# Two transformer-like blocks on eight cores: where operands lie, and when own weights are loaded

## The edit

Five things. The left operands of the output products get a fifth slot, and the second one moves, into the half of the area `TURNED` that is free then, so that own blocks can be put at `XS + 16 K` sooner. The own blocks 2, 3 and 4 are issued after earlier events (after the product `M2`, after the last weight split, and right after `M7`), and the places of all own blocks are dealt anew. The split of the last `w_out` block moves ahead of that of `M3`. Score-weighted x1 and the sums of the scores become split float32r products, which need x1 and the scores as high and low parts; the bias row of v is loaded once and not four times. Block 3 of the weights goes into the raw buffer that block 2 leaves free, without waiting for block 1.

```diff
-    YLH, YLL = ([at(f"y_left{i}_{s}", [P, 4, 256], XS + 8 * K1 * i + o, f32r) for i in range(4)]
+    YLH, YLL = ([at(f"y_left{i}_{s}", [P, 4, 256], home + o, f32r)
+                 for i, home in enumerate((XS, XS + 16 * K1, XS + 8 * K1, TURNED + 16 * K1, TURNED + 24 * K1))]
...
+    X1H = at("x1_hi", [P, TT, D], TURNED + 16 * K1, f32r)
+    X1L = at("x1_lo", [P, TT, D], A, f32r)
+    SCORES_H = at("scores_t_hi", [P, TT, H * OWN], A + 56 * K1, f32r)
+    SCORES_L = at("scores_t_lo", [P, TT, H * OWN], A + 71 * K1, f32r)
...
-            return VM_RAW if n == first["vm"] else RAW[n % 2]
+            return VM_RAW if n == first["vm"] else RAW[(n + (n > 2)) % 2]
...
-        WO_LEFT_SLOT = (0, 1, 2, 3, 0, 1, 2, 1, 2)
+        WO_LEFT_SLOT = (0, 1, 2, 3, 0, 4, 2, 4, 2)
...
-        place_of = [9, 8, 0, 1, 3, 2, 4, 9]
+        place_of = [9, 8, 4, 0, 1, 3, 2, 9]
...
-        place_of += [5, 0, 1, 3, 2]
+        place_of += [5, 4, 0, 1, 3]
...
-        place_of += [6, 7, 4, 9, 5, 0]
+        place_of += [6, 2, 9, 5, 4]
...
-        place_of += [(10, 1, 3, 2, 6, 7, 4, 9, 5, 0)[(i - LAST_PLACE) % 10] for i in range(LAST_PLACE, len(streams))]
+        place_of += [(7, 10, 0, 1, 3, 6, 2, 9, 5, 4)[(i - LAST_PLACE) % 10] for i in range(LAST_PLACE, len(streams))]
...
-                pe.wait_ge(own_scores, 1)
-                for i in range(2): drained(pe, ("past", i))
+                pe.wait_ge(scores_lo, 1)
+                pe.wait_ge(x1_rows_lo, TT)
...
-                        last = pe.matmul(dst[:, r], RES[:, j, tile_of(c)], PT[:, j, :], start=j == 0, stop=j == TT - 1)
+                        last = three(dst[:, r], X1H[:, j, tile_of(c)], X1L[:, j, tile_of(c)], SCORES_H[:, j, :], SCORES_L[:, j, :],
+                                     j == 0, j == TT - 1)
...
-                    last = pe.matmul(dst[32 * j:32 * j + 32, 0:H * OWN], ONES[:, 0:32], PT[:, j, :], start=True, stop=True)
+                    pe.matmul(dst[0:1, 0:H * OWN], ONE[:, :], SCORES_H[:, j, :], start=j == 0, stop=False)
+                    last = pe.matmul(dst[0:1, 0:H * OWN], ONE[:, :], SCORES_L[:, j, :], start=False, stop=j == TT - 1)
...
                 wo_left_hi(4, M1)
+                split(WO + 3)
                 wo_split(M3, M2)
...
-                split(WO + 3)
...
+            act.wait_ge(x1_done, TT)
+            for j in range(TT):
+                act.activation(X1H[:, j, :], RES[:, j, :], ACT.Copy).then_inc(x1_rows_hi, 1)
...
+            act.wait_ge(own_scores, 1)
+            for i in range(2): drained(act, ("past", i))
+            act.activation(SCORES_H[:, :, :], PT[:, :, :], ACT.Copy).then_inc(scores_hi, 1)
...
+            def x1_rows_lower(j):
+
+                dve.wait_ge(x1_rows_hi, j + 1)
+                lower(X1L[:, j, :], RES[:, j, :], X1H[:, j, :]).then_inc(x1_rows_lo, 1)
+
+            for j in range(TT - 1): x1_rows_lower(j)
...
+            dve.wait_ge(scores_hi, 1)
+            lower(SCORES_L[:, :, :], PT[:, :, :], SCORES_H[:, :, :]).then_inc(scores_lo, 1)
+            x1_rows_lower(TT - 1)
...
-            for j in range(TT):
-                pool.dma_start(V_BIAS[32 * j:32 * j + 1, :, :], a["bias_rows"][2 * B_V:2 * B_V + 2, :].unsqueeze(0)).then_inc(v_bias_in, 16)
+            pool.dma_start(V_BIAS[:, :, :], a["bias_rows"][2 * B_V:2 * B_V + 2, :].unsqueeze(0)).then_inc(v_bias_in, 16)
...
-                if n > 2 and n != 4:
-                    sp.wait_ge(w_lo, more + (n - 1))
+                if n > 3:
+                    sp.wait_ge(w_lo, n - 2 if n == 4 else n - 1)
...
+            sp.wait_ge(*wo_done[M2])
+            load_own(2)
             sp.wait_ge(w_lo, ENDS)
-            load_own(2)
+            load_own(3)
...
+            sp.wait_ge(x_lo, len(WO_LEFT))
+            load_own(1)
...
-            sp.wait_ge(x_lo, len(WO_LEFT))
-            load_own(1)
             sp.wait_ge(*wo_done[M7])
-            load_own(3)
-            full(sp, ("wo", 6, 1))
             load_own(4)
```

More of the change, by code:

```diff
@@ L295, in two_blocks @@
     Q_ROWS = at("q_own_rows", [P, 2 * P], A + 39 * K1)
-    PSUMS = at("score_sums", [P, H * OWN], A + 70 * K1)
+    PSUMS = at("score_sums", [1, H * OWN], A + 70 * K1)
     PT = at("scores_t", [P, TT, H * OWN], A + 71 * K1)
@@ L304, in two_blocks @@
     HALF_PICK = at("half_picks", [LO + BIAS_ROWS, 8, OWN], A + 77 * K1, f32r)
-    V_BIAS = at("v_bias_rows", [P, 2, GW], A + 66 * K1)
+    V_BIAS = at("v_bias_row", [1, 2, GW], A + 66 * K1)
     LEVEL_MASK = at("level_masks", [P, LEVELS + 1, OWN], A + 75 * K1)
@@ L359, in two_blocks @@
         x_in = [sem(f"x_in{j}") for j in range(TT // 2)]
-        poolw_in, vm0_loaded, m_spilled = sem("poolw_in"), sem("w_vm0_in"), sem("m_spilled")
+        poolw_in, vm_loaded, m_spilled = sem("poolw_in"), {n: sem(f"w_block{n}_loaded") for n in (2, 3)}, sem("m_spilled")
         ones_set = sem("ones_set")
@@ L384, in two_blocks @@
         own_turned, x1_hi = sem("x1_t_chunk"), sem("x1_t_hi")
-        v_bias_in, v_bias_zero = sem("v_bias_row_in"), sem("v_bias_zeros_set")
+        x1_rows_hi, x1_rows_lo, scores_hi, scores_lo = (sem(s) for s in ("x1_rows_hi", "x1_rows_lo", "scores_t_hi", "scores_t_lo"))
+        v_bias_in = sem("v_bias_row_in")
         zeros_set, bias_in, bias_hi, bias_lo = (sem("bias_rows_" + s) for s in ("zeros_set", "in", "hi", "lo"))
@@ L1229, in gla_values @@
                         used(last, g)
-                        pe.wait_ge(v_bias_in, 16 * TT)
+                        pe.wait_ge(v_bias_in, 16)
                         for h in order:
-                            pe.matmul(dst[h % 2][half(h // 2), 0:DV], PSUMS[:, OWN * h:OWN * h + OWN], V_BIAS[:, h // 2, DV * (h % 2):DV * (h % 2) + DV],
+                            pe.matmul(dst[h % 2][half(h // 2), 0:DV], PSUMS[0:1, OWN * h:OWN * h + OWN], V_BIAS[0:1, h // 2, DV * (h % 2):DV * (h % 2) + DV],
                                       start=False, stop=False)
@@ L1311, in split @@
                 w = blocks[n][2].shape[1] * blocks[n][2].shape[2]
-                act.wait_ge(*((vm0_loaded, 16) if n == first["vm"] else (w_loaded[n % 2], loads + 16 * (n // 2 + 1 - 2 * (n % 2 == 0)))))
+                act.wait_ge(*((vm_loaded[n], 16) if n in vm_loaded else (w_loaded[n % 2], loads + 16 * max(1, n // 2 - (n % 2 == 0)))))
                 if n >= 2 and slot_of(n) != 2:
@@ L1719, in _ @@
             b = full(act, "sums")
-            ins = act.activation(PSUMS[:, :], b[:, 0:H * OWN], ACT.Copy)
+            ins = act.activation(PSUMS[:, :], b[0:1, 0:H * OWN], ACT.Copy)
             free(ins, "sums")
@@ L2369, in _ @@
                               AX.X, ALU.add).then_inc(own_scores, 1)
+            for i in range(2): drained(dve, ("past", i))
+            dve.wait_ge(scores_hi, 1)
+            lower(SCORES_L[:, :, :], PT[:, :, :], SCORES_H[:, :, :]).then_inc(scores_lo, 1)
+            x1_rows_lower(TT - 1)
             drained(dve, "a_u")
@@ L2512, in _ @@
             pool.wait_ge(own_scores, 1)
-            pool.memset(V_BIAS[:, :, :], 0.0).then_inc(v_bias_zero, 1)
-            pool.wait_ge(v_bias_zero, 1)
-            for j in range(TT):
-                pool.dma_start(V_BIAS[32 * j:32 * j + 1, :, :], a["bias_rows"][2 * B_V:2 * B_V + 2, :].unsqueeze(0)).then_inc(v_bias_in, 16)
+            pool.dma_start(V_BIAS[:, :, :], a["bias_rows"][2 * B_V:2 * B_V + 2, :].unsqueeze(0)).then_inc(v_bias_in, 16)
             pool.dma_start(WST[:, :, :], a["w_s_own"]).then_inc(mixer_in, 16)
@@ L2532, in load @@
             def load(n, src, more=0):
-                if n > 2 and n != 4:
-                    sp.wait_ge(w_lo, more + (n - 1))
+                if n > 3:
+                    sp.wait_ge(w_lo, n - 2 if n == 4 else n - 1)
                 k, c = blocks[n][2].shape[1:]
-                sp.dma_start(RAW[n % 2][:, 0:k * c].rearrange("p (k c) -> p k c", c=c), src).then_inc(w_loaded[n % 2], 16)
+                sp.dma_start(raw_of(n)[:, 0:k * c].rearrange("p (k c) -> p k c", c=c), src).then_inc(vm_loaded.get(n, w_loaded[n % 2]), 16)
             def load_own(i):
@@ L2563, in _ @@
             load_part(1, 4, 8, w_loaded[1])
-            sp.dma_start(four_chunks(VM_RAW), blocks[2][2]).then_inc(vm0_loaded, 16)
+            load(2, blocks[2][2])
             load_x(0)
```

## The program it belongs to

```python
def first_block(x, mem, ...):                       # S = 512 tokens, D = 1024
    proj = rmsnorm(x) @ w_in                        # q, k, v, o, z_a, gates, u, z_b, qc, z_c
    y_a = mlstm_branch(...) * silu(z_a)             # 512 wide each
    y_b = pool_branch(...) * silu(z_b)
    y_c = mem_attn_branch(qc, mem, ...) * silu(z_c) # keys, values from rmsnorm(mem) @ w_mem_kv
    x = x + concat([y_a, y_b, y_c]) @ w_out         # called x1 below
    return rmsnorm(x)

def second_block(x, ...):
    p = x @ w_in_2 + b_in_2                         # a_u, a_v, q, k, v, r, a_low, g_a, g_b
    y_a = spatial_gating(a_u, a_v, ...)
    o = gla_chunked(q, k, v, log_f)                 # v = x @ w_v + b_v
    m = sigmoid(g_a) * y_a + sigmoid(g_b) * norm(o) * silu(r)
    h = layer_norm(ALPHA * x + m @ w_out_2)
    f = square(relu(h @ w_ff1)) @ w_ff2             # 1024 -> 4096 -> 1024
    return layer_norm(ALPHA * h + f)
```

## Baseline

| | |
|---|---|
| time, median of 3 | 532.28 us (531.74 to 532.89) |
| profiled execution | 533.23 us; span of its slowest core 531.1 us |
| spans of the eight cores | 525.0 to 531.1 us, granted clock 0.995 to 0.998 |
| PE, DVE, ACT, POOL busy | 97%, 58%, 42%, 7% of the span |
| 0 to 20 us | PE 17.21 us busy, DMA share 0.88 |
| 285 to 300 us | PE 15.00 us busy, DMA shares 0.92, 0.76, 0.75 in its thirds |
| 300 to 330 us | PE 30.00 us busy, DMA share 0.76, 201 GB/s |
| 330 to 445 us | PE 114.54 us busy, DMA share 1.00, 327 GB/s |
| 490 to 531 us | PE 31.82 us busy, DMA share 0.74 |

### Its profile

One profiled execution on the slowest core, in us unless ns is written; L12 is line 12 of the kernel. 1 busy time (PEld: TensorE's weight loads), 2 busy tenths in 40 slices (PEclk: granted clock), 3 DMA queues, 4 the chain that ended last, 5 costly groups with the idle time before them and its releaser, 6 DMA issues.

```text
span 531.1 us, 6743 instructions; the slowest of 8 cores (525.0 to 531.1 us)
## 1 busy us (share of the span) xinstructions
PE 516.1 (97%) x2729; PEld 382.3 (72%) x2729; DVE 305.6 (58%) x444; ACT 223.4 (42%) x299; POOL 38.3 (7%) x66
## 2 busy tenths in 40 slices
PE   8989999999999999999999999999999999999993
PEld 7967888888888888888888888873676774533320
DVE  2577859787878876677898967535446014300002
ACT  3674846657743316835355345438323111011000
POOL 0113100000000010000000102100000200200000
PEclk9999999999999999999999999999999999999998
DMA  8966898561222221220298887999999999999991
GB/s 232 317 213 188 202 277 228 94 199 68 91 80 80 79 80 38 98 94 30 89 258 193 152 236 207 317 318 348 336 318 304 333 347 312 303 352 342 339 328 70
DMA packets 13647, 112.70 MB, mean 212 GB/s; under 512 B 2092, under 2 KB 2924, under 8 KB 4528
## 3 DMA queue, kind: packets, MB, share of 16 engines
q1 hardware_dynamic: 11360, 101.21, 58.5%
q0 software_dynamic: 1888, 10.77, 10.1%
q10 hardware_dynamic: 368, 0.28, 0.3%
HBM read 111.99 MB, written 0.27 MB: 211 GB/s over the span
## 4 chain that ended last, share of the span: by engine, by line
PE 86%; DMA 10%; DVE 1%; ACT 1%; issue 1%; SPq 0%; POOL 0%; POOLq 0%; DVEq 0%
PE bank L648 19%; PE bank L650 19%; PE bank L649 19%; PE bank L1072 12%; DMA own_w<-in_w_own 6%; PE bank L1197 3%; PE bank L1158 3%; PE bank L743 3%; DMA mem_k_w_and_mem_t<-in_first 2%; DMA residual<-in_x 2%; PE bank L860 2%; PE bank L1225 1%; PE bank L1107 1%; PE bank L1129 1%; PE bank L1239 1%; PE bank L1171 1%
## 5 line engine op out<-in xcount | busy, mean ns | idle before, releaser
L648 PE MATMUL bank<-act_t_hi,w_hi 128*128 128x512 f32 x224 | 88.0, 393 | 0.0
L650 PE MATMUL bank<-act_t_hi,w_lo 128*128 128x512 f32 x224 | 87.3, 390 | 0.0
L649 PE MATMUL bank<-act_t_lo,w_hi 128*128 128x512 f32 x224 | 87.2, 389 | 0.0
L1753 DVE TENSOR_TENSOR w_lo<-w_raw,w_hi 128x2048 fp32r<-128x2048 f32 (+1 forms) x22 | 43.8, 2000 | 22.1 <-ACT w_hi L1319 21.5
L650 PEld LDWEIGHTS bank<-act_t_hi,w_lo 128*128 128x128 f32 x224 | 42.0, 188 | 8.9
L648 PEld LDWEIGHTS bank<-act_t_hi,w_hi 128*128 128x128 f32 x224 | 42.1, 188 | 8.5
L649 PEld LDWEIGHTS bank<-act_t_lo,w_hi 128*128 128x128 f32 x224 | 42.1, 188 | 8.5
L2417 DVE BATCH_NORM_STATS2 bn<-bank 128x6 f32<-128x512 f32 x2 | 1.4, 700 | 67.2 <-PE bank L1072 67.2
L1319 ACT ACTIVATE w_hi<-w_raw 128x2048 fp32r<-128x2048 f32 (+1 forms) x19 | 33.7, 1774 | 7.0 <-PE bank L650 6.9
L1072 PE MATMUL bank<-own_w,hidden_t 128*64 128x512 f32 x128 | 29.0, 597 | 2.8 <-DMA own_w<-in_w_own 2.7
L1072 PE MATMUL bank<-own_w,x_t_chunk 128*64 128x512 f32 x128 | 28.3, 595 | 0.0
(11 more groups left out here) (388 smaller groups left out, 1079.1 us busy)
## 6 DMA issues: line engine op xcount, KB each, us to landing
own_w<-in_w_own SPq DMA_DIRECT2D x30, 2048.0 KB, 18.5
w_raw<-in_w_blocks SPq DMA_DIRECT2D x19, 1024.0 KB, 6.0
w_vo_sums<-in_vo_quadrants POOLq DMA_DIRECT2D x4, 1024.0 KB, 9.8
w_out_sums<-in_wo_quadrants POOLq DMA_DIRECT2D x4, 1024.0 KB, 9.1
own_w<-in_w_own SPq DMA_DIRECT2D x4, 1024.0 KB, 32.9
w_vo_sums<-in_vo_quadrants SPq DMA_DIRECT2D x3, 1024.0 KB, 7.0
residual<-in_x SPq DMA_DIRECT2D x2, 1024.0 KB, 14.7
w_out_sums<-in_wo_quadrants SPq DMA_DIRECT2D x2, 1024.0 KB, 11.8
```

The source lines that it names most:

```text
L648: pe.matmul(dst, lh, rh, start=start, stop=False, skip_group_check=onto)
L649: pe.matmul(dst, lh, rl, start=False, stop=False, skip_group_check=onto)
L650: return pe.matmul(dst, ll, rh, start=False, stop=stop, skip_group_check=onto)
L1753: return dve.tensor_tensor(dst, src, hi.bitcast(f32), ALU.subtract)
```

## On the chip

The kernel needs nearly the same time, 0.5% more.

The changed kernel took 535.13 us (median of 7), the kernel before 532.44 us (median of 7, the same chips). The ratio is 1.005, with a 95% interval of 1.0034 to 1.0066: slower by half a per cent, where 527.0 us had been forecast.

The account below looks back on a forecast made before the run. TensorE, busy 97% of the span, was taken to bound the kernel; 1.6 (score-weighted x1) + 1.2 (start) + 2.5 (end) = 5.3 us, so 532.3 becomes 527.0 us, range 524.5 to 530.0 us.

Parts of the forecast that it names:

- the gain at the end: Last products: own blocks issued at about 285 and 295 us cut TensorE's 2.7 us of waits for them; 2.5 us gained.
- the strongest way to a slower time: Output products: an early own block shares engines with accumulating loads, a sum comes late, TensorE stalls; about 535 us, slower 0.06.
- The start: Start of kernel: block 3 in the free half lets x's loads issue some 14 us sooner; 1.2 us gained.
- Score-weighted x1: On TensorE: 96 split products replace 64 instructions, saving 2.3 us, less about 0.4 and 0.3 us; 1.6 us left.

## Afterwards

### Why the prediction was wrong

**The main cause.** The changed kernel takes 535.13 us and not 532.44 us mainly because own weight blocks of 2 MB (of the second block's weights) are issued at about 283 us and at 289 to 297 us, while 1 MB weight quadrants are being added to the sums of the output product by accumulating DMAs. The accumulation of the third of the five weight sums, issued at about 285 us, which took 8.6 to 9.9 us before, takes 15.5 to 18.3 us on seven of the eight cores (9.6 us on the eighth, where the own block had gone out 6.2 us ahead of it); the split of that sum starts at 301 to 303 us on seven cores and not at 294 to 298 us. The stage from the first output product to the mixer's values grows from 92.6 to 97.9 us. With only the issue of the own blocks moved clear of the sums, and the bias rows put ahead of one of them, the stage was 92.7 us again and the kernel took 0.9954 of the time before (533.17 us beside 535.34 us; interval 0.9937 to 0.9971). All else of the change was in that kernel, so the issue times turn a gain of 0.46% into a loss of 0.5%, about 5 us; the two ratios come from separate comparisons, each with its own kernel before. The Trainium skill, "DMA: Bandwidth & Descriptors", section "Queues, rings and completion order", says that each DMA engine takes turns, packet by packet, between the queues that have work for it. The trace agrees as far as it goes: the accumulation from GpSimd's queue is slowed beside SyncE's blocks, from 9.4 to 15.5 us on the slowest cores, and not stopped.

**Which step failed.** The prediction looked for room in the mean busy share of the DMA engines (0.76 from 300 to 330 us), counted a gain of 2.5 us at the end for own blocks sent at about 285 and 295 us and not at 305 and 321 us, and put the harm that they could do at nothing in its sum. That term failed: it measured 5.3 us in the stage of the output products, and the gain at the end came to 0.8 us. Between 285 and 300 us, where the blocks were really sent, the busy share before was 0.92, 0.76 and 0.75, and what moved there was a chain: accumulate, split, next accumulate. Its latency counts, not the idle share. The prediction did name this course as the strongest way to a slower time, with about 535 us, and both the course and the time came true; but it gave a slower kernel a chance of only 0.06, without working out the slack. Numbers for the slack stood in the trace before, on the slowest core: the third sum's accumulation was issued at 287.68 us and landed after about 9.4 us, its split takes 4.2 us, and TensorE came to need it at about 307 us. That leaves about 6 us. After the change the accumulation took 6 to 9 us longer on seven cores, and TensorE came sooner.

**What came on top of the wait.** TensorE waited 2.3 us for the split of the third sum and 2.1 us for the turned x1 on the slowest core. Its granted clock, 1.00 until then, was 0.90 in the 5 us that hold the second wait and 0.76 in the 5 us behind them, a mixture of its two levels of 1.2 and 2.4 GHz (0.50 from 334 to 337 us), and the output products of that core took about 2 us more (405, 398 and 396 ns a matmul in place of 392, 389 and 390, 72 of each). The prediction knew no such term. The clock fell so on four cores, behind waits of 2.0 to 3.3 us; on the other four, waits of 1.5 to 3.1 us at the same place left it at 1.00. The Trainium skill, "TensorE: Matmul & The Clock Gate", section "What's actually happening", has the clock set by how busy the array has recently been. The trace agrees in part: the clock of the slowest core falls in and behind a stretch in which TensorE was busy 2.94 of 5 us, but did not fall behind one with 2.71 of 5 us at 305 us. Why one wait costs clock and another does not stays open.

**The gain at the end.** It was to be 2.5 us, since TensorE would no longer wait for own blocks. Its waits for them on the slowest core were 2.7 us before and 1.4 us after, and the second half of the feed-forward part is 0.8 us shorter on the median core; but TensorE also came to it 2.8 us later. The lead of the own blocks itself was lost at 335 us: in both kernels the next own block is issued only when the last output product is done, and this came later, so that the DMA share was 0.00 from 335 to 340 us, where it had been 0.96 before. A load that is made sooner helps only if the loads behind it can follow sooner. What early blocks would bring at the end if they harmed no sum stays open, as no kernel had both; with one block early and the stage only 1.2 us longer, the second half of the feed-forward part took 32.3 us on the median core, against 30.9 us in the trace of the kernel before.

**What was right.** The start was to bring 1.2 us and brought 1.4 on the median core: the first output product starts at 272.4 us and not at 273.8, and the wait for the normed x fell from 1.5 to 0.2 us on the slowest cores. That rests on one execution of each; the three cores that had not waited for the normed x before gained nothing (270.6 to 272.1 us before, 271.8 to 272.3 after). Score-weighted x1 as 96 split products and not 64 instructions was to bring 1.6 us and brought 1.7 us in its own stage; a wait of 0.4 us for the sums of the scores in the next took a little back. Both changes stayed in the kernel with the own blocks moved clear of the sums, which was 0.46% faster than before; part of them ended in its waits of 4.1 us for own blocks on the slowest core.

**A trap in the same queue.** With three own blocks put in the queue just ahead of the bias rows, 64 KB took 14 to 20 us and the kernel 550.45 us. The change, too, issues the bias rows behind an own block; there they landed in 3.2 to 4.9 us, against 1.8 to 3.6 us before, since that block had been sent 5 to 7 us earlier. This is no second cause of the loss: in the kernel with the blocks moved clear of the sums the rows also went out behind a block and took 2.9 to 4.9 us, and TensorE waited at most 0.6 us for the turned x1.

### What to carry to other kernels

Before a large load is moved into a stretch where the DMA engines seem idle, list the transfers that are in flight there and the slack of each: a chain of dependent transfers can leave the engines partly idle and still have no time to lose. A wait that releases a large load must not be the one that releases a critical smaller one: in these runs an accumulation issued 3 us ahead of an own block (the kernel before and the one with its whole issue order) landed after 9.1 to 10.6 us on 15 of 16 cores (13.0 us on one), and one issued 0.4 us behind it after 13.2 to 17.1 us on 16 cores. And ask of every load made sooner what the load behind it waits for, for otherwise the lead can end in an idle stretch.

### What the runs showed of the hardware

- An accumulating DMA of 1 MB from HBM landed in 8.6 to 9.9 us with no own block under way (third sum, eight cores), in 11.3 to 15.0 us with one own block of 2 MB issued 0.6 to 4.6 us ahead of it, and in 15.5 to 18.3 us on the seven cores where one was issued between 4.2 us ahead of it and 0.1 us behind it and another about 7 us behind it.
- Two loads of 32 KB issued behind three of 2 MB in the same queue landed after 19.0 and 19.8 us, at 342.9 and 344.0 us; the third of the 2 MB loads landed at 343.6 us.
- The granted clock of one core did not fall after a wait of 2.3 us that ended at 307.6 us, and fell to 0.90 and then 0.76 (0.50 from 334 to 337 us) after one of 2.1 us that ended at 333.0 us; on another core it stayed at 1.00 after a wait of 3.1 us.
- Split products of 128x128 by 128x256 follow each other every 0.122 us (11.67 us for 96), against 0.219 us for each of the 64 instructions of the 32 unsplit ones: three split products cost 0.36 us and one unsplit 0.44 us.
